# Four forgetting heads scored two at a time on half the rows, with the decay brought over by DMA

### What is the reference?

```python
fq = _rms_norm(_split_heads(fx_q, FOX_HEADS), q_norm_g)
fk = _rms_norm(_split_heads(fx_k, FOX_HEADS), k_norm_g)
log_f = log_sigmoid((f_raw + b_f)).transpose(0, 2, 1)
...
# per block of 128 queries, start..end, keys 0..end
logits = einsum('bhqd,bhkd->bhqk', q, k) * scale           # scale = 64 ** -0.5
logits = logits + log_f_cum[q][:, None] - log_f_cum[k][None, :]
p = softmax(where(causal, logits, neg), axis=-1)
out = einsum('bhqk,bhkd->bhqd', p, v)
```

### What does the change do?

The heads' operands become plain 64-row slices (`fqT`, `fkT`), without the extra rows. All four heads are scored in one visit of TensorE at k = 10, two heads beside each other on the two halves of the rows, into four banks. The cumulative sum, scaled by -8, is copied by four DMAs on ScalarE's queue from one partition each to all 128 partitions, 256 numbers per partition. GpSimd adds the causal mask to it, and VectorE adds the outcome to all 384 columns of a head's scores. The GpSimd filling of the extra rows goes.

```diff
-            tenant(f"fs{hh}", 2 + hh % 2)
+            tenant(f"fs{hh}", (2, 3, 6, 7)[hh])
...
-        fqp, fkp = piece(5632, FOX_H, T), piece(9216, FOX_H, T)
+        fqT, fkT = piece(5632, 2, T), piece(6144, 2, T)
+        fox_bias = [piece(at, 3, P) for at in (6656, 9088, 9472, 9856)]
...   GpSimd
-            pool.wait_ge(*given_back("v"))
-            for j, dst in enumerate((fqp, fkp)):
-                pool.tensor_copy(dst, C(C_SEL + 4 * j, 4).unsqueeze(2).broadcast_to([P, FOX_H, T]))\
-                    .then_inc(s("fox_filled"), 1)
+            pool.wait_ge(s("decay_spread"), 16 * FOX_H)
+            for i in range(FOX_H):
+                b = fox_bias[i]
+                me.step(pool, pool.tensor_tensor(b[:, 0, :], b[:, 1, :], C(C_NEG), ALU.add))
+                pool.tensor_tensor(b[:, 2, :], b[:, 2, :], C(C_NEG), ALU.add).then_inc(s("fox_biased"), 1)
...   ScalarE
                 if k == 9:
+                    act.wait_ge(s("forget_made"), 1)
+                    for i in range(FOX_H):
+                        row = 64 * (1 - i % 2) + i // 2
+                        act.dma_start(fox_bias[i][:, 1:3, :], lsa[row:row + 1, :].unsqueeze(1).broadcast_to([1, P, T]))\
+                           .then_inc(s("decay_spread"), 16)
                     four_heads_out("so", 4)
...   VectorE, masked_max
+                if hh < MOBA_H:
+                    ...
+                else:
+                    i = hh - MOBA_H
+                    dve.wait_ge(s("fox_biased"), i + 1)
+                    me.step(dve, dve.tensor_tensor(bank(name)[:, 0:384], bank(name)[:, 0:384],
+                                                   fox_bias[i].rearrange("p a b -> p (a b)"), ALU.add))
...   VectorE, fox_normed
-                for par in range(2):
-                    r = slice(64 * par, 64 * par + 64)
-                    dve.scalar_tensor_tensor(out=dst[r, par::2, :], in0=two(name)[r], scalar=V(name + "g")[r],
-                                             in1=frs[j][r], op0=ALU.mult, op1=ALU.mult).then_inc(*frees(name))
+                dve.scalar_tensor_tensor(out=dst, in0=two(name), scalar=V(name + "g"), in1=frs[j],
+                                         op0=ALU.mult, op1=ALU.mult).then_inc(*frees(name))
...   VectorE, forget_sums
-                for par in range(2):
-                    o = 64 * (1 - par)
-                    for dst, at, scale in ((fqp, o, 1.0 / SCALE), (fkp, o + 32, -1.0 / SCALE)):
-                        ins = dve.tensor_scalar(dst[at:at + 2, par::2, :],
-                                                lsa[at:at + 2, :].unsqueeze(1).broadcast_to([2, 2, T]), scale, None,
-                                                ALU.mult)
-                ins.then_inc(s("forget_made"), 1)
+                dve.tensor_scalar(lsa, lsa, -1.0 / SCALE, None, ALU.mult).then_inc(s("forget_made"), 1)
...   TensorE
-            def fox_scores(i):
-                name = f"fs{i}"
-                take_bank(pe, name)
+            def fox_scores():
+                for i in range(FOX_H):
+                    take_bank(pe, f"fs{i}")
                 pe.wait_ge(*given_back("fk"))
-                pe.wait_ge(s("forget_made"), 1)
-                o = bank(name)
-                pe.matmul(o[:, 0:P], fqp[:, i, 0:P], fkp[:, i, 0:P], start=True, stop=True)
-                mm = pe.matmul(o[:, P:3 * P], fqp[:, i, P:T], fkp[:, i, :], start=True, stop=True)
-                mm.then_inc(*fills(name))
+                for p in range(2):
+                    pair = [(bank(f"fs{i}"), slice(64 * (i % 2), 64 * (i % 2) + 64)) for i in (2 * p, 2 * p + 1)]
+                    for o, r in pair:
+                        pe.matmul(o[:, 0:P], fqT[r, p, 0:P], fkT[r, p, 0:P], start=True, stop=True)
+                    for i, (o, r) in enumerate(pair):
+                        pe.matmul(o[:, P:3 * P], fqT[r, p, P:T], fkT[r, p, :], start=True, stop=True)\
+                          .then_inc(*fills(f"fs{2 * p + i}"))
...
-                if 10 <= k <= 13:
-                    fox_scores(k - 10)
+                if k == 10:
+                    fox_scores()
```

More of the change, by code:

```diff
@@ L303, in build @@
                      ("cb", 1), ("u", 0)):
-            tenant(n, b, 2 if n in ("fq", "fk") else 1)
+            tenant(n, b)
         tenant("f", 4)
@@ L1392, in masked_max @@
                 dve.wait_ge(*full(name))
-                me.step(dve, dve.tensor_tensor(halves(bank(name)[:, 0:384]), halves(bank(name)[:, 0:384]),
-                                               C(C_NEG).unsqueeze(1).broadcast_to([P, 2, P]), ALU.add))
+                if hh < MOBA_H:
+                    me.step(dve, dve.tensor_tensor(halves(bank(name)[:, 0:384]), halves(bank(name)[:, 0:384]),
+                                                   C(C_NEG).unsqueeze(1).broadcast_to([P, 2, P]), ALU.add))
+                else:
[3 more added lines that the diff above has]
+                                                   fox_bias[i].rearrange("p a b -> p (a b)"), ALU.add))
                 c = 48 + 8 * (hh % 2)
@@ L1687, in fox_normed @@
                 dve.wait_ge(s("f_rstd"), j + 1)
-                dve.wait_ge(s("fox_filled"), 2)
-                name, dst = ("fq", "fk")[j], (fqp, fkp)[j]
-                for par in range(2):
-                    r = slice(64 * par, 64 * par + 64)
-                    dve.scalar_tensor_tensor(out=dst[r, par::2, :], in0=two(name)[r], scalar=V(name + "g")[r],
-                                             in1=frs[j][r], op0=ALU.mult, op1=ALU.mult).then_inc(*frees(name))
+                name, dst = ("fq", "fk")[j], (fqT, fkT)[j]
+                dve.scalar_tensor_tensor(out=dst, in0=two(name), scalar=V(name + "g"), in1=frs[j],
+                                         op0=ALU.mult, op1=ALU.mult).then_inc(*frees(name))
             def forget_sums():
                 dve.wait_ge(s("f_ln"), 1)
-                dve.wait_ge(s("fox_filled"), 2)
                 me.step(dve, dve.scalar_tensor_tensor(out=lse, in0=fz, scalar=0.0, in1=lsa, op0=ALU.min,
```

### What does the profiler show before the change?

How to read it: one execution, slowest core, us unless ns; L and a number is a source line. 1 busy time by engine, 2 the same in 40 slices (tenths; PEclk the granted TensorE clock), 3 DMA queues, 4 the chain that set the end, 5 groups by cost and what they waited for, 6 DMA issues and landing times.

```text
span 712.0 us, 11312 instructions
## 1 busy us (share of the span) xinstructions
PE 707.3 (99%) x4380; PEld 629.4 (88%) x4380; DVE 562.1 (79%) x675; ACT 374.6 (53%) x460; POOL 52.3 (7%) x62
## 2 busy tenths in 40 slices
PE   9999999999999999999999999999999999999998
PEld 8997887888888888999999888988988888888887
DVE  5989868899998889987678888877788665566574
ACT  6545476765555455666565454444466334433341
POOL 1345200001110000021000000000000000000000
PEclk9999999999999999999999999999999999999999
DMA  8865325356555455436345444454617555555521
GB/s 340 311 204 190 134 104 178 122 185 226 177 199 214 177 181 193 160 133 257 142 154 181 152 172 171 178 195 160 237 60 266 207 178 184 203 203 177 181 116 59
DMA packets 19753, 129.18 MB, mean 181 GB/s; under 512 B 2304, under 2 KB 2816, under 8 KB 5120
## 3 DMA queue, kind: packets, MB, share of 16 engines
q1 hardware_dynamic: 19568, 128.51, 50.3%
q10 hardware_dynamic: 144, 0.10, 0.1%
HBM read 126.50 MB, written 1.05 MB: 179 GB/s over the span
## 4 chain that ended last, share of the span: by engine, by line
PE 93%; DVE 4%; DMA 1%; issue 1%; SPq 0%; ACT 0%; POOL 0%; DVEq 0%; POOLq 0%
PE ps L1960 21%; PE ps L1935 13%; PE ps L1936 13%; PE ps L1937 13%; PE ps L1968 11%; PE ps L1980 8%; PE ps L1985 4%; DVE low L1163 2%; DMA arena<-arena 1%; PE ps L2209 1%; PE ps L1907 1%; PE ps L2217 1%; PE ps L2005 1%; PE ps L1892 1%; PE ps L2012 1%
## 5 line engine op out<-in xcount | busy, mean ns | idle before, releaser
L682 ACT ACTIVATE hiw<-raw 128x2048 fp32r<-128x2048 f32 x115 | 220.0, 1915 | 200.2 <-PE ps L1968 99.7
L1163 DVE TENSOR_TENSOR low<-raw,hiw 128x2048 fp32r<-128x2048 f32 x115 | 267.7, 2331 | 59.2 <-ACT hiw L682 58.5
L1960 PE MATMUL ps<-xx,hiw 128*128 128x512 f32 x656 | 156.2, 390 | 0.0
L1960 PEld LDWEIGHTS ps<-xx,hiw 128*128 128x128 f32 x656 | 121.5, 188 | 24.4
L1968 PEld LDWEIGHTS ps<-xx,low 128*128 128x128 f32 x656 | 83.9, 191 | 3.0
L1968 PE MATMUL ps<-xx,low 128*128 128x256 f32 x656 | 85.2, 283 | 0.0
L1935 PE MATMUL ps<-hiw,yhi 128*128 128x512 f32 (+1 forms) x210 | 82.1, 391 | 0.0
L1936 PE MATMUL ps<-low,yhi 128*128 128x512 f32 (+1 forms) x210 | 81.5, 388 | 0.0
L1937 PE MATMUL ps<-hiw,ylo 128*128 128x512 f32 (+1 forms) x210 | 81.4, 387 | 0.0
L1935 PE MATMUL ps<-xx,hiw 128*128 128x256 f32 x240 | 68.7, 286 | 0.0
L1512 DVE TENSOR_REDUCE arena<-ps 128x512 f32<-128x1024 f32 x41 | 50.0, 1221 | 23.5 <-PE ps L1968 23.4
(11 more groups left out here) (295 smaller groups left out, 957.8 us busy)
## 6 DMA issues: line engine op xcount, KB each, us to landing
raw<-in_slabs SPq DMA_DIRECT2D x116, 1024.0 KB, 4.8
vec<-in_vec SPq DMA_DIRECT2D x1, 1258.5 KB, 7.7
cst<-in_cst SPq DMA_DIRECT2D x1, 1220.0 KB, 14.2
h<-in_x SPq DMA_DIRECT2D x2, 512.0 KB, 4.3
raw<-in_slabs SPq DMA_DIRECT2D x2, 512.0 KB, 6.5
arena<-arena SPq DMA_DIRECT2D x16, 64.0 KB, 5.0
out<-h SPq DMA_DIRECT2D x1, 512.0 KB, 2.7
out<-h SPq DMA_DIRECT2D x1, 256.0 KB, 2.1
```

The lines of the kernel that those rows point to most:

```text
L682: act.activation(hiw[:, n % SPLIT, :], raw[:, n % RAW, :], ACT.Copy).then_inc(hi_made, 1)
L1163: dve.tensor_tensor(low[:, n % SPLIT, :], raw[:, n % RAW, :], hiw[:, n % SPLIT, :].bitcast(F32), ALU.subtract).then_inc(lo_made, 1)
L1960: pe.matmul(banks[:, c, :], hi[:, kt, cc_], xx[:, kt].rearrange("p a b -> p (a b)"), start=kt == 0, stop=False)
```

### How long did it take before?

| | |
|---|---|
| median of 3 executions | 712.66 us (712.1 to 712.69) |
| the profiled execution's own time | 713.67 us |
| its span, first to last instruction | 712.0 us |
| TensorE busy | 707.3 us, 99% of the span |
| VectorE, ScalarE, GpSimd busy | 562.1, 374.6, 52.3 us |
| HBM and DMA | 129.18 MB, mean 181 GB/s |

### Faster or slower?

The kernel now needs 1.1% more time.

The changed kernel takes 720.57 us (median of 4 runs, 719.63 to 720.62), the kernel before 712.46 in the same comparison: ratio 1.0106, 95% interval 1.0094 to 1.0118. It is slower by 8.1 us, as forecast (722.8; range 711.5 to 730).

The account below looks back on a forecast made before the run. TensorE, busy 707.3 of 712.0 us, was taken as the bound. Saved work -0.87, stall +9.3 and slow pace after it +1.7 sum to +10.1 us: median 722.8 us from 712.66, range 711.5 to 730.

Parts of the forecast that it names:

- Bound and mechanism: TensorE, busy 707.3 of 712.0 us, bounds the kernel; late copies make it wait before the first transposes.
- TensorE's work: Forgetting heads' scores: one visit of 1.73 us replaces four costing 2.60, saving 0.87 us (0.77 to 0.87).
- When the copies are issued: ScalarE's queue: four issues of 0.59 us each, the first at 378.83.
- The pace: Copies read from one partition: 27 GB/s, 4.9 us each, 14 us for four with some overlap; landing 394.3.
- The step through GpSimd and VectorE: After landing: 1.0 us for two GpSimd additions, then 4.4 us from VectorE's first mask addition to TensorE's release.
- The stall: TensorE waits for the probabilities before its first transposes: 9.3 us (4.8 to 14.8).
- The clock: TensorE's pace may be low after the pause: 1.7 us, the middle of 0 to 3.4.
- ScalarE: Four DMA issues hold ScalarE 2.4 us, fitting an idle hole of 4.02 us after L809: cost 0.
- Quick copies: Rival: the single source is read as fast as any other; stall 0 to 2.4 us, 711.8 to 714.2 us; chance 0.31.
- Shares by partition: Rival: one partition gives only 4.5 GB/s, 29 us per copy; stall about 111 us, 826 us; chance 0.02.
- More gain: Rival: TensorE gains more than counted, the wait harmless; two bubble-free pairs give 711.4 us; chance 0.07.
- The signs: Timeline: 64-row block of about 1.7 us, hole before L2209, copies landing after 10 us or more, engines' share high.

Follow-up runs that it names:

- experiment 1: Changed kernel with each of the four copies read from all 128 partitions instead of one (values differ): 712.02 us, ratio 0.9987.
- experiment 3: Changed kernel, complete, with a semaphore for each copy and the sums moved to free columns: 711.67 us, ratio 0.9989.
- experiment 2: Changed kernel without the four copies; GpSimd adds the mask to each partition's own sums (values differ): 712.03 us, ratio 0.9987.
- experiment 4: Kernel before with the same four copies added into unused columns, nothing on TensorE's path waiting for them: 712.96 us, ratio 1.0002.
- experiment 5: Changed kernel, complete, with 26 matmuls of zeros on TensorE ahead of the first transposes: 718.6 us, ratio 1.0081.
- the two visits: Changed kernel with a semaphore for each copy, its two pairs of heads scored at k = 10 and k = 12: 712.88 us, ratio 1.0001.
- the best version found: Changed kernel, complete, with a semaphore for each copy: 711.67 us, ratio 0.9989.
- the kernel with rows 64 and 65: Changed kernel with two copies, from rows 64 and 65, in place of four (values differ): 716.15 us, ratio 1.0047.

### Why was the prediction right, point by point?

- **Bound and mechanism.** Right. TensorE had no hole before; the added wait made one, before the first transposes; experiments 1 and 3 show that it comes from the copies' single source together with the wait of head 0 for all four.
- **TensorE's work.** 1.73 us forecast for the visit, 1.66 found; a saving of 0.87 forecast, 0.94 found; without the wait it was 1.0 by the trace (experiment 2).
- **When the copies are issued.** Wrong by 4 us, of which 1.15 is only that this execution reached the visit earlier. I put the first at 378.83, behind the rounding of the slab. It went out at 374.88, before that rounding had even begun at 375.79, although it stands behind it in ScalarE's list. But no packet moved before 378.8, where I had reckoned 380.3; a slab's packets ran until 379.0, and experiment 4, without one, had its first packet 1.2 us after the issue. That the delay ate up the early issue was luck: nothing in the forecast had it.
- **The pace.** The term that was mis-sized. I took 27 GB/s for one source and then some overlap, which made 14 us for the four. In the changed kernel it was 49 GB/s and no overlap: 10.6 us. In order was right, the figure for one source too low by almost half, and the overlap, for which no row stood, pulled the 19.5 us of four copies in order the right way by luck. In experiment 4 the same four took 14.8 us, so 49 is no fixed figure either. Landing was 389.69 instead of 394.3, 0.1 us ahead of the stated 389.8 to 399.8 (whose early end is 390.1 by its own terms, 378.83 + 1.5 + 9.8). Counted from the visit's start it is 7.6 us against 11.1.
- **The step through GpSimd and VectorE.** 1.0 + 4.4 us forecast, 1.16 + 4.63 found. The extra 0.2 is in L1426, which took 0.56 us instead of 0.35 while a GpSimd addition ran beside it.
- **The stall.** 9.3 forecast (4.8 to 14.8), 6.0 to 6.2 found: 3.4 less by the pace, 0.2 more by L1426.
- **The clock.** 1.7 forecast (0 to 3.4), 2.84 found, shown by experiment 5. The forecast took the slow start in rows 9 for "pace alone", since the clock reads 1.00 there; but the record of the granted clock in that trace begins only at 7.3 us, when those matmuls are nearly over, so it says next to nothing about them. Behind the pause here the clock did stand at 0.5. The middle of 0 and 3.4 was a guess, and its error of 1.1 us cancelled part of the stall's 3.1: by luck 722.8 came nearer to 720.6 than its terms were.
- **ScalarE.** Priced at nothing because 2.4 us fit into a hole of 4. The third and fourth issue took 6.76 us together and L814 came at 382.93. Nothing was lost by it (experiment 4), but the margin was thinner than I had written, as the two visits show.
- **Rivals.** Quick copies: what experiment 1 makes of them, a ratio of 0.9987 against a forecast of 711.8 to 712.3 for 712.66, which is 0.9988 to 0.9995. Shares by partition: refuted by 49 GB/s from one. More gain: the best version found is 0.1% below the kernel before.
- **The signs.** The block, the hole and its releaser came as named. The copies' landing was 6.7 to 12.0 us with a median of 9.9, where I had asked for 10 or more of all; and the engines' share for them was 54.9%, not high.

### What carries over to other kernels?

A DMA that spreads one partition over many is paced by its source: here 29 to 49 GB/s, about a fifth or less of the 228 GB/s at which the same bytes came from 128 partitions. Let each consumer wait for its own copy, in the order in which the copies arrive; here that alone turned +1.1% into -0.1%. Where TensorE is the bound, reckon a wait of several us twice, once for its length and once for the clock behind it.

### What did the runs show that I had not expected?

- In the pause of 6.0 us the granted clock fell to 0.5, that is 1.2 GHz, 5.2 us after TensorE's last matmul, and stood there for 6.8 us, 6.0 of them with TensorE at work, which lost 2.84. With a pause of 0.95 us it did not fall. In the kernel with rows 64 and 65 the pause was 2.44 us in the profiled run, which kept the clock and was the fastest of its four (714.46); two of the others (716.58, 716.88) show a mean clock of 0.998.
- One partition was read faster (49 GB/s) than the 26 GB/s of one busy engine from rows 7. The Trainium skill, "SBUF — State Buffer", Door 1: The DMA port swizzle, gives 27.6 GB/s for one port, measured on partitions 0 to 3; for reading a single partition the measurement here is higher, though the first 4 us of experiment 4 (28 GB/s) come near the page's figure; the measurements decide.
- A GpSimd addition took 0.45 us alone and 2.61 while VectorE's L1173 ran beside it (392.17 and 392.18 above). The Trainium skill, "SBUF — State Buffer", Who interferes with whom, says that a VectorE instruction with two inputs in SBUF and a GpSimd instruction that reads SBUF contend, and that the loser is blocked until the other is through; these rows agree: VectorE took its usual 2.28, and the addition ended just behind it.
- With two copies queued, the third and the fourth issue on ScalarE's queue took long, 6.76 us together where the first two took 0.56 and 0.62; with the copies from 128 partitions the third and fourth took 1.59 together.
